# Moving the last block's retention gates, merges and four query tiles of a hybrid encoder block into the attention loop

### Which function is being tuned?

```
proj = rmsnorm(x) @ w_in                      # split: rq rk rv rg | aq ak av ag | mr ma
ret  = group_norm(bidirectional_retention(rq, rk, rv))
y_r  = (silu(rg) * ret) @ w_ret_o
aq, ak = per-head rmsnorm(aq), per-head rmsnorm(ak)     # 16 query heads, 4 key heads of 64
att  = window_attention(aq, ak, av, sink)     # 128-token blocks, three key blocks each
y_a  = (silu(ag) * att) @ w_attn_o
out  = x + (sigmoid(mr) * y_r + sigmoid(ma) * y_a) @ w_out
```

### What was edited?

- Iterations 0 to 3 of the retention loop get two dense groups each, at p = 0 and 3: the 8 g groups of block 0. Silu's results are kept until their block is done: `gstore` gives each of the 32 a place of its own, mostly in slots of `k_tok` whose keys have been used up, so Silu now waits for the scores that read a slot.
- POOL's 8 products of a block are made 4 before and 4 after the power of the iteration that begins the next block; those of block 3 one after every second power in the attention keys' stage.
- Iterations 16 to 19 are gone. Iterations 4 to 15 have 6 groups each as before, in the order `RSEQ`: m and y groups of block i//4 - 1 mixed with g groups of block i//4. The 16 m and y groups of block 3 are done in attention steps 0 to 15 (`HEAD`).
- The Sigmoid is made as a Tanh of half the argument, with the factor 1/2 drawn into the group norm's variance (one more operand in L1038) and `merge` as (tanh + 1) * y. As built, ACT's program holds 3 loads of a function table where it held 10.
- The attention queries' stage has 12 tiles (`NQ4`) and 2 heads' tables in each of tiles 2 to 9. The other 4 tiles are done as 8 halves of 512 columns in attention steps 16 to 23: 8 matmuls in one bank, ACT's square, DVE's sum over 512 columns and mean, POOL's power over 8 columns, DVE's scaling (`qhalf_norm`), and two steps later 4 PE transposes and ACT's copy.
- In the attention loop every one of the 120 steps now has a dense group, and they alternate between banks 5 and 6; the transposes use the two halves of bank 7.
- w_ag and w_ma are loaded in two halves each from POOL in steps 6, 9, 14 and 16, w_ao in step 24; the places of most tensors from the third stage on are moved.

```diff
+    RSEQ = [("m", 0), ("m", 1), ("g", 0), ("g", 1), ("g", 2), ("g", 3), ("y", 0), ("m", 2), ("y", 1), ("m", 3), ("y", 2), ("m", 4),
+            ("g", 4), ("y", 3), ("m", 5), ("g", 5), ("y", 4), ("m", 6), ("g", 6), ("y", 5), ("m", 7), ("g", 7), ("y", 6), ("y", 7)]
     def dense_of(i, p):
-        g = 6 * (i - 4) + p
-        return None if g < 0 else (g // 24,) + DENSE[g % 24]
+        if i < 4:
+            return (0, "g", 2 * i + p // 3) if p in (0, 3) else None
+        kind, j = RSEQ[(6 * i + p) % 24]
+        return (i // 4 if kind == "g" else i // 4 - 1), kind, j
...
+    HEAD = [(3, "r" + kind, j) for kind, j in DENSE] + [(3, "q", n) for n in range(8)]
     def gate_of(st):
-        g = st - 24
-        return None if g < 0 else (g // 24,) + DENSE[g % 24]
+        return HEAD[st] if st < 24 else ((st - 24) // 24,) + DENSE[st % 24]
...
-                e.activation(out=sigb[c % 2], in_=src, func=AF.Sigmoid).then_inc(sig_done, 1)
+                e.activation(out=sigb[c % 2], in_=src, func=AF.Tanh, scale=0.5).then_inc(sig_done, 1)
...
+        def qhalf_norm(n):
+            e.wait_ge(qh_rs, n + 1)
+            if n >= 2:
+                e.wait_ge(qh_tr, n - 1)
+            e.tensor_tensor(out=tmpm[n % 2].rearrange("p (h c) -> p h c", h=8),
+                            in0=banks[5 + n % 2].rearrange("p (h c) -> p h c", h=8),
+                            in1=qrs[n % 2][:, 0:8].unsqueeze(2).to_broadcast([128, 8, 64]), op=ALU.mult).then_inc(qh_n, 1)
...
+        def gate_bank(st):
+            if st == 0:
+                e.wait_ge(qn_done, NQ4)
+            elif st == 1:
+                e.wait_ge(qc_done, NQ4)
+            else:
+                tb, kind, j = gate_of(st - 2)
+                c = 8 * tb + j
+                if kind == "m":
+                    e.wait_ge(th_done, th_no("m", c) + 1)
+                elif kind == "q":
+                    e.wait_ge(qh_n, j + 1)
+                else:
+                    e.wait_ge({"rm": sig_done, "ry": mg_done, "g": gu_done, "y": yu_done}[kind], c + 1)
+            return banks[5 + st % 2]
```

More of the change, by code:

```diff
@@ L224, in build @@
     sqq = [A(40, 4096, F32), A(36, 4096, F32)]
-    qn = [A(202.25 + 2 * j, 2048, BF16) for j in range(2)]
+    qn = [A(32 + 2 * j, 2048, BF16) for j in range(2)]
     kss = [A(47.5 + j / 64, 16, F32) for j in range(2)]
@@ L513, in prog_pool @@
                             op=ALU.pow).then_inc(krs_done, 1)
-        e.wait_ge(kvx_done, 18)
-        e.wait_ge(kv_done, 2 * NOWN - 2)
-        e.dma_start(out=w_ag, in_=win_v[:, :, C_AG:C_AG + 1024]).then_inc(ld_wag, 16)
-        for i in range(NOWN):
+            if ex % 2 == 1 and ex < 16:
+                gate_product(3, ex // 2)
+        for i in range(NQ4):
             e.wait_ge(qms_done, i + 1)
@@ L1471, in prog_pe @@
         scores(0)
-        for i in range(NOWN + 4):
-            if i < NOWN:
-                outputs(i)
+        for i in range(NOWN):
+            outputs(i)
             if i < NOWN - 1:
```

474 lines of the change are left out of this document (293 added, 181 removed).

### Where does the old version spend its time?

The page is one execution under the profiler, slowest core; times in us unless marked ns, Lnnn a source line. Parts: engine busy times, 40 slices in busy tenths (PEclk is TensorE's granted clock), DMA queues, the critical chain, the costliest instruction groups (busy, mean ns, idle before and its releaser), DMA issues.

```text
span 1302.3 us, 23343 instructions; the slowest of 8 cores (1299.6 to 1302.3 us)
## 1 busy us (share of the span) xinstructions
PE 1199.9 (92%) x7164; PEld 601.3 (46%) x7164; DVE 708.8 (54%) x1390; ACT 608.5 (47%) x1042; POOL 272.8 (21%) x266
## 2 busy tenths in 40 slices
PE   3899999999999998966999999979967999999998
PEld 2444444444444454444555554434423444444443
DVE  3655556555464632455454542256767777777233
ACT  5744443443434665643435443245556656565200
POOL 0000000000000111211414133046620223232410
PEclk9999999999999899987999999999965999999999
DMA  8676877777765508240000002404062000001853
GB/s 253 221 193 175 197 197 187 192 193 189 194 169 139 178 23 127 35 65 1 2 1 1 2 1 45 65 1 66 1 95 36 2 1 2 2 1 37 191 199 156
DMA packets 44118, 124.83 MB, mean 96 GB/s; under 512 B 4064, under 2 KB 6496, under 8 KB 44000
## 3 DMA queue, kind: packets, MB, share of 16 engines
q1 hardware_dynamic: 25248, 88.19, 20.4%
q0 software_dynamic: 18752, 35.16, 18.6%
HBM read 149.58 MB, written 8.39 MB: 121 GB/s over the span
## 4 chain that ended last, share of the span: by engine, by line
PE 79%; issue 7%; DVE 7%; ACT 5%; DMA 1%; DVEq 0%; POOL 0%; SPq 0%; ACTq 0%; POOLq 0%
PE ps_all L1243 40%; PE ps_all L1269 14%; PE ps_all L1257 12%; PE ps_all L1586 2%; PE ps_all L1278 2%; PE ps_all L1599 2%; ACT arena L573 1%; DVE arena L1172 1%; ACT ps_all L801 1%; DMA arena<-w_in 1%; DVE arena L1113 1%; DVE arena L1127 1%; ACT arena L769 1%; PE ps_all L1424 1%; PE ps_all L1608 1%
## 5 line engine op out<-in xcount | busy, mean ns | idle before, releaser
L1243 PE MATMUL ps_all<-arena 128*128 128x512 bf16 (+1 forms) x2832 | 622.5, 372 | 1.6 <-DVE arena L1219 1.2
L1243 PEld LDWEIGHTS ps_all<-arena 128*128 128x128 bf16 x2832 | 269.9, 99 | 274.3 <-issue 12.2
L1269 PE MATMUL ps_all<-arena 128*128 128x512 bf16 x896 | 213.6, 382 | 5.2 <-DVE arena L918 2.8
L1257 PE MATMUL ps_all<-arena 128*128 128x512 bf16 x896 | 213.2, 381 | 0.0
L579 ACT ACTIVATE arena<-ps_all 128x1024 bf16<-128x1024 bf16 x64 | 65.5, 1024 | 200.6 <-PE ps_all L1278 199.6
L573 ACT ACTIVATE arena<-arena 128x1024 bf16<-128x1024 f32 x130 | 136.7, 1052 | 20.8 <-DVE arena L942 10.0
L1172 DVE TENSOR_TENSOR arena<-ps_all,arena 128x512 bf16<-128x512 f32 x192 | 124.4, 685 | 35.2 <-ACT ps_all L801 34.6
L1269 PEld LDWEIGHTS ps_all<-arena 128*128 128x128 bf16 x896 | 87.6, 98 | 113.5 <-issue 10.7
L1257 PEld LDWEIGHTS ps_all<-arena 128*128 128x128 bf16 x896 | 85.4, 98 | 91.9 <-issue 1.8
L801 ACT ACTIVATE ps_all<-ps_all 128x512 f32<-128x512 f32 x192 | 105.0, 579 | 48.3 <-PE ps_all L1586 46.5
L902 DVE TENSOR_TENSOR arena<-ps_all,arena 128x512 bf16<-128x512 f32 x112 | 77.1, 689 | 75.3 <-PE ps_all L1257 75.2
(11 more groups left out here) (135 smaller groups left out, 1138.8 us busy)
## 6 DMA issues: line engine op xcount, KB each, us to landing
arena<-x SPq DMA_DIRECT2D x146, 512.0 KB, 4.9
arena<-xT POOLq DMA_DIRECT2D x48, 256.0 KB, 5.0
arena<-w_in POOLq DMA_DIRECT2D x5, 2048.0 KB, 18.1
out<-arena SPq DMA_DIRECT2D x16, 512.0 KB, 2.8
arena<-w_in POOLq DMA_DIRECT2D x8, 384.0 KB, 8.2
arena<-w_in SPq DMA_DIRECT2D x2, 1024.0 KB, 11.1
arena<-w_in POOLq DMA_DIRECT2D x2, 1024.0 KB, 10.1
arena<-w_ret_o POOLq DMA_DIRECT2D x1, 2048.0 KB, 16.0
```

What stands on the lines that cost most here:

```text
L1243: ins = e.matmul(out, lhsT=lhs(k), rhs=rhs(k), start=(k == 0), stop=(k == n - 1))
L1257: ins = e.matmul(banks[t % 2], lhsT=xT[t % NXT][:, k, :], rhs=wk_g[:, k, :], start=(k == 0), stop=(k == 7))
L1269: ins = e.matmul(banks[2 + c % 2], lhsT=xb[gi % 2][:, j, 128 * kk:128 * (kk + 1)], rhs=kw[gi % 2][:, j, :], start=(j == 0), stop=(j == NOW ...
```

### How long did it take before?

| | |
|---|---|
| median of 3 runs | 1305.36 us (1305.03 to 1305.49) |
| the profiled execution's own time | 1303.85 us |
| its span, first to last instruction, slowest core | 1302.3 us |
| spans of the 8 cores | 1299.6 to 1302.3 us |
| PE busy | 1199.9 us (92%) |
| DVE, ACT, POOL busy | 708.8 (54%), 608.5 (47%), 272.8 us (21%) |
| chain that ended last | PE 79%, issue 7%, DVE 7%, ACT 5% |

### Faster or slower?

New time over old: 0.9715, so faster.

The changed kernel takes 1268.18 us, median of 4 runs (1267.27 to 1268.84); the kernel before took 1305.42 beside it. The ratio is 0.9715, 95% interval 0.9696 to 0.9734: 37 us faster, where 40.5 were forecast. Its profiled execution took 1267.27 us, by 1303.85 for the one of before.

The account below looks back on a forecast made before the run. PE's work was taken to bound the kernel except in iterations 0 to 3 and attention steps 0 to 23. Terms -41.6 - 16.9 - 2 - 4 + 21.0 + 3 = -40.5 us gave 1265 us, range 1252 to 1279.

Parts of the forecast that it names:

- Iterations 16 to 19 and the four query tiles: Retention loop and queries' stage: 24 groups removed, -41.6 us; four query tiles leaving their stage, -16.9 us.
- Iterations 0 to 3: Start of the retention loop: 8 groups fit into PE's waits and the clock stays up longer, -2 us.
- Iterations 4 to 15: Retention loop: table loads in iterations 5, 9 and 13 go, -4 us; POOL's late power is covered and costs nothing.
- The failure case (6 us): Iterations 4, 8 and 12: if the cover for POOL's late power failed, 3 x 2 = 6 us.
- The keys' stage: Attention keys' stage: POOL's product behind every second power starts the next some 0.35 us late; nothing is lost.
- Attention steps 0 to 15: Start of attention: 16 m and y groups at 2.57 us a step, 41.1 us in all, at a clock of 1.00.
- Steps 16 to 23: Attention steps with query halves: a DVE and POOL ring sets 4.07 us a step, 32.6 us in all.
- Two banks and the ends: Attention: +1 us from 8 g groups past step 96, each 0.1 us short; +2 for entry and last query tile's chain.
- Query halves at PE's pace: Rival, steps 16 to 23: DVE-POOL ring covered, 2.77 us a step, kernel at 1254.6 us; chance 0.12.
- PE at 1.2 GHz in the filled places: Rival, iterations 0 to 3 and query halves: clock stays low; 1284 us together, 1274 for one alone; chance 0.22.
- The two-bank ring stalls: Rival, all 120 attention steps: groups wait for their bank's reader, kernel slower than before; 1325 us at 0.5 a step; chance 0.03.
- The retention loop gives nothing: Rival, iterations 4 to 15: a microsecond more each and nothing won from the loads, 1281 us; chance 0.05.

Follow-up runs that it names:

- thin_g0: The changed kernel with the eight g chains of block 0, in retention iterations 0 to 3, cut from eight matmuls to one each: 1273.7 us, ratio 0.9761.
- thin_kprod: The changed kernel with block 3's eight gate products in the attention keys' stage over 32 columns in place of 512: 1270.11 us, ratio 0.9716.
- pow4: The changed kernel with GpSimd's power of the query halves over 4 columns in place of 8: 1265.17 us, ratio 0.9694.
- pow16: The changed kernel with GpSimd's power of the query halves over 16 columns in place of 8: 1279.98 us, ratio 0.9807.
- thin_head: The changed kernel with the 16 m and y chains of attention steps 0 to 15 cut from eight matmuls to one each: 1264.54 us, ratio 0.9681.
- rawcopy: The changed kernel with ScalarE copying each projected query half to a bf16 buffer, scaling and transposes one step later: 1264.13 us, ratio 0.9676.

### Why the prediction came out as it did

The mechanism held: the kernel is PE's work wherever PE is full, and a group moved from there to a place with waits gains its 1.73 us less what it costs in the new place. The size came out 3.3 us short. That is nearer than the terms deserve: by the table they gave about 7 us too little in some places (2.2 behind step 26, 1.7 in iterations 4 to 14, 1.45 at the entry, 1.2 in the keys' stage) and about 4 too much in others (2.1 in iterations 0 to 3, 1.7 in the query halves), so part of the agreement is luck.

- **Iterations 16 to 19 and the four query tiles:** -41.4 and -16.6 by -41.6 and -16.9. The second table head in eight tiles cost nothing, as taken.
- **Iterations 0 to 3:** the direction and the reason held (thin_g0 puts them back to 48.1 us). The size was low: -4.1 by -2, with cores between -2 and -5.
- **Iterations 4 to 15:** this is the step that failed. The loads' 3.9 us went, but "five groups lie between, 8.7 us, so I take nothing" was the wrong cover. I followed the late power to the transposes at the iteration's end and not to the key copy, which stands behind the normalisation on ScalarE and ahead of the scores in the middle. Two of three iterations paid 0.9 us. Nor had I considered that the late power would bring VectorE's shift together with GpSimd's scaling of the keys, which made it 0.7 and 0.9 us longer just in these two. With the products behind the power the stretch shows -4.0, the term as forecast. The failure case (6 us) was too high, as only the part beyond the copy's slack counted. By its own sign the prediction was to be wrong "if the power in iterations 4, 8 and 12 holds up the transposes"; it held up the scores.
- **The keys' stage:** +1.2 us where nothing was taken. POOL's products account for 0.35 (thin_kprod); they slowed VectorE's mean from 0.17 to 0.30 us, which I had not considered.
- **Attention steps 0 to 15:** 40.8 us by 41.1 for steps 2 to 17, at a clock of 0.99.
- **Steps 16 to 23:** the power took 1.64 us, the sum 0.68 and the scaling 0.69, as interpolated. The rest of the stage agrees too: three steps took 12.2 us (the sum at 952.71 to the one at 964.94), 4.08 each by 4.07. Of the two bounds (28 us with a short power, 42 with a long one), pow4 and pow16 gave 26.9 and 41.0, each about 1 lower. The 30.9 of the table is below 32.6 because its last steps' scores run ahead of the last halves, and 2.2 us more than before follow behind step 26: PE still waits 1.1 us for a scaling, and the halves' transposes stand there.
- **Two banks and the ends:** +0.9 by +1 in the tail, but not in the way forecast: not eight g groups each 0.1 us late, but three that start 2.02 to 2.05 us after the one before, where the others take 1.73. The agreement of this term is luck. The entry took +3.45 us by itself, where 2 was for all the ends. PE waited 3.9, 2.3 and 1.3 us for the last tiles, and the first chain then ran at half clock, where its seven matmuls more than one cost 3.0 us (thin_head).
- **The rivals.** *Query halves at PE's pace* fell, as its price of 2.77 us a step is below VectorE's own 3.2 (rawcopy: 25.6 us in 8 steps). *PE at 1.2 GHz in the filled places* fell but for that first chain: 0.97 (0.91 on core 0) and 0.99. The Trainium skill, in "TensorE: Matmul & The Clock Gate", section "A second HAM failure mode: psum-queue depth-cycling", warns that short idle times between chains cycling through PSUM banks cost clock; the two-bank ring shows waits of 0.8 to 1.1 us before each of eight chains and a clock of 1.00. *The two-bank ring stalls* fell: the chains from step 26 to 95 wait 1.1 us in all, for the last half's scaling (groups of core 7):

```profile
L1372 PE MATMUL ps_all<-arena 128*128 128x512 bf16 x553 | 130.9, 379 | 1.1 <-DVE arena L1345 1.1
L1725 PE MATMUL ps_all<-arena 64*128 64x512 bf16 x140 | 32.7, 384 | 3.4 <-DVE arena L1276 3.4
```

  With the scores' 3.4 us PE waits 4.5 us for DVE there, more than the 3.7 of before that the prediction had named as its limit. So this sign of being wrong came true by 0.8 us, through the last half, which reaches past step 26; the ring itself stalls nothing there.

- *The retention loop gives nothing* fell by -6.4 us.

### What carries over to other kernels?

Before moving dense work, look for stretches where TensorE waits at half clock. In a row of them a chain that costs 1.73 us elsewhere cost 0.2 us, while the first one, alone at the half clock, cost 3.0; and taking chains out of such a place made the kernel slower. When something is made late on one engine, follow every instruction queued behind its reader on that engine, not only the reader's own output: here it was a copy in the same queue. Ask too what the late instruction will now run beside: a shift of 0.16 us took 0.85 and 1.05 next to a product of the engine that made it late. A short operation on another engine in the middle of an in-order sequence is paid in full in each round, until its reader is put one round later; here that needed a copy to free the bank and gave 5 us.
